# Second layer's modulation beside the down-projections, samples between up-projections, queries beside the norm

## The chip, the cores and the metric

The kernel runs as one program on all 8 cores of one Trainium2 chip. The cores share nothing but the chip's memory: each computes its own part of the batch. The time is the device time in microseconds (us) of the slowest core, and less is better. A core has five engines that each run their own instruction list in order: TensorE (PE in the profile, matrix products), VectorE (DVE), ScalarE (ACT), GpSimd (POOL) and SyncE (SP). In this kernel GpSimd issues the transfers of weights, and SyncE those of inputs and outputs. The engines wait for each other with semaphores, and products go to eight banks of PSUM.

## What is computed

Two layers, for two groups of requests with shared weights: 16 prompt sequences of 2048 tokens, and 32 samples of 16 tokens with cached state. The reference, cut to what the change touches:

```python
mod = (silu(c) @ w_ada + b_ada)                      # w_ada: 1024 x 6144 for each layer
sh1, sc1, g1, sh2, sc2, g2 = split(mod, 6)
h = rms_norm(x, norm_mix) * (1 + sc1) + sh1
proj = h @ w_in                                      # z | xBC | dt | q | k | v, 2056 columns
y_ssd = ssd_mixer(z, silu(conv4(xBC)), softplus(dt)) # chunked scan with decay, gated by silu(z)
q, k = rms_norm(q, q_norm), rms_norm(k, k_norm)      # 8 query heads, 2 key heads of 64
o = banded_sink_attention(q, k, v)                   # window of 128, chunks of 64
x = x + g1 * (concat([y_ssd, o]) @ w_out)
h = rms_norm(x, norm_ffn) * (1 + sc2) + sh2
u, gt = split(causal_conv3(h @ w_up), 2)             # 2 x 2816 columns
x = x + g2 * ((silu(gt) * u) @ w_down)
```

The output holds both groups' results and the new states and caches. Weights are bf16 in the products, converted from f32 by the transfer that loads them.

## The kernel before

Each core has two prompt sequences (indices 0 and 1) and four samples, whose 64 tokens form one narrow tile of index 2. The prompts are cut into tiles of 512 tokens. There are four passes over the sequences; a pass runs both layers, and a layer's stage has a tile of each sequence: key (pass, layer, index). The samples' tile is only in the last pass, behind the other two in each layer. The 16 prompt tiles' jobs, in order, are `mains`.

The mixer of a tile runs beside the MLP of the tile before it. `walk(p, e)` (from line 292) writes one order of parts, and every engine replays that same order with its own functions (`pe_up`, `ac_up`, `dv_up`, `po_up` and so on); an engine without a share in a part skips it. So a part's place in `walk` is its place on each engine. The parts, in the order before:

- `begin`, `vd` (products for v and the step size dt: 32 matmuls of 136 columns), `dt1`; then `xb` 0 to 5: one projection of 8 matmuls of 512 columns (L513) and one convolution of 4 (L525), with `tri`, `acs` and `sel` (running sums of the decay) between. `nst` and `nap` 0 to 7 are the norm ahead of the MLP: statistics, then for each of 8 slices of the model dimension one DVE operation into TMPF (L1042) and one ACTIVATE into HTB (L818). They stand between `xb` 0 and `xb` 2.
- `up` 0 to 21: two up-projections of 8 matmuls each (L764), 16 a step, whose weights WU come in four buffers. They start at `xb` 3, and go on between `z` 0 to 3 (the gate's products, 8 each, L534). `upend` ends the last product on GpSimd and issues the eight loads of output weights from GpSimd.
- `qk` 0 to 5, all behind the last up-projection: for each of four queries and one key 8 products (L567), a square and its sum over a head (L575), ln and exp on ACT (L885, L888), one DVE operation.
- `r` makes a block's decay factors on GpSimd (L1507, twice), then for each of four blocks of 128 tokens `e` (two products of B and C, L586, five transposes, L591, then the decay products, L599), `y4`, `l`, `mt`, `s` (scores), `m`, `o`, with half steps of the down-projection (`dn`, 16 in all, 11 matmuls each, L791) between.
- `wo` 0 to 7: the output projection (L750), beside the next tile's first norm.

```python
            if b == 0:
                e.wait_ge(*on("adtl", j))
...
            for part, w in ((0, ADTH), (1, ADTL)):
```

These lines of `po_r` show what the first pair of factors waits for, beside its place in the order: DVE's low part of the decays.

The modulation table is made by `mod` 0 to 47: a piece is 256 columns of `w_ada`, 16 small products on TensorE, and two DVE operations; the pieces come through three of the WU buffers. Eight pieces stand ahead of the first norm, the other forty between the parts of the first tile's mixer, so that both layers' tables are complete before the first output projection. WIN, the input projection's weights, is loaded with the first eight pieces, and both tiles' inputs are issued at the start. `load_win` reloads WIN for the next stage from half down steps 0 to 7.

In the last pass the MLP of index 1 carries the samples' MLP too: bank 7 (`B_UPS`) holds the samples' up-projection, which DVE copies out. The samples' own mixer is written out at the end of each stage of pass 3, with six half down steps between its parts.

## Time and profile before

| | |
|---|---|
| median of 3 runs | 4074.02 us (4056.15 to 4511.95) |
| the profiled execution | 4047.54 us |
| its span on the slowest core | 4045.6 us (all cores 4013.3 to 4045.6) |
| TensorE busy | 3439.2 us, 85% |
| VectorE | 2264.4 us, 56% |
| ScalarE | 1882.1 us, 47% |
| GpSimd | 1791.5 us, 44% |
| read from memory | 761.38 MB, 193 GB/s over the span |
| chain that ended last | PE 64%, DMA 9%, DVE 9%, ACT 8%, issue 7%, POOL 2% |

The page divides the span in 40 slices, and gives for each the share of busy time in tenths. TensorE's reads `0648999998999899998999999988999768899677`, and the clock that was granted to it `9758999999999999999999999999999879999799`: the weak places are the first slices and some late ones. The chain is followed back from the last instruction, at each step to what released it. A busy share of the whole span is a mean over stages with different limits, so the timeline of a single tile and the windows of a stretch are read beside it. Busy times of TensorE come from modelled ends of its matmuls, and spans on GpSimd are rough.

### The profile page before, as it was taken

What the parts mean: (1) busy time and instruction counts of PE and PEld (TensorE: products, weight loads), DVE (VectorE), ACT (ScalarE), POOL (GpSimd) and SP (SyncE); (2) the same over time, 40 slices, a digit from 0 to 9 for tenths busy, and PEclk for the clock granted to TensorE, in tenths of its full rate; (3) what the DMA queues carried; (4) which work ended last, traced back from release to release, by engine and by line L of the source; (5) the groups of instructions that cost most, each with busy time, mean ns of one, the idle gap of its engine ahead of it and who ended that gap; (6) DMA issues with size and microseconds to landing.
All of it is one profiled execution on the core that took longest, in us unless ns stands there. A gap on an engine that the chain in (4) does not pass through costs nothing.

```text
span 4045.6 us, 62570 instructions; the slowest of 8 cores (4013.3 to 4045.6 us)
## 1 busy us (share of the span) xinstructions
PE 3439.2 (85%) x18172; PEld 1533.3 (38%) x18172; DVE 2264.4 (56%) x4005; ACT 1882.1 (47%) x3901; POOL 1791.5 (44%) x2215
## 2 busy tenths in 40 slices
PE   0648999998999899998999999988999768899677
PEld 0223344443434344443434343433434334343333
DVE  1135656565656566564656565655656438666375
ACT  0215545453636455553636464544546336455342
POOL 3134545444354445453553544454545334345332
PEclk9758999999999999999999999999999879999799
DMA  9894756467656755476656664585656255455365
GB/s 149 94 120 81 123 91 105 79 111 146 105 107 114 121 90 95 79 125 122 114 111 104 109 114 80 92 141 104 114 105 115 41 104 95 68 89 92 50 107 101
DMA packets 206943, 415.39 MB, mean 103 GB/s; under 512 B 33680, under 2 KB 86800, under 8 KB 206608
## 3 DMA queue, kind: packets, MB, share of 16 engines
q0 software_dynamic: 174560, 370.03, 57.3%
q1 hardware_dynamic: 32056, 41.37, 3.4%
q8 instruction: 161, 2.64, 0.3%
q14 instruction: 166, 1.36, 0.1%
HBM read 761.38 MB, written 20.84 MB: 193 GB/s over the span
## 4 chain that ended last, share of the span: by engine, by line
PE 64%; DMA 9%; DVE 9%; ACT 8%; issue 7%; POOL 2%; ACTq 0%; DVEq 0%; SPq 0%; POOLq 0%
PE pp L764 27%; PE pp L791 12%; PE pp L750 5%; DMA WU<-wada 4%; DMA WD<-wdn 4%; PE pp L513 3%; PE pp L534 3%; PE pp L525 2%; PE pp L712 2%; DVE SMP L1328 2%; PE pp L629 1%; PE pp L631 1%; PE pp L567 1%; DVE TMPF L1042 1%; DVE R L1249 1%
## 5 line engine op out<-in xcount | busy, mean ns | idle before, releaser
L764 PE MATMUL pp<-HTB,WU 128*128 128x512 bf16 x5632 | 1241.6, 380 | 3.6 <-DVE HTB L1036 3.6
L764 PEld LDWEIGHTS pp<-HTB,WU 128*128 128x128 bf16 x5632 | 549.2, 98 | 661.6 <-issue 7.7
L791 PE MATMUL pp<-ACTT,WD 128*128 128x512 bf16 x2816 | 680.0, 392 | 43.8 <-DMA WD<-wdn 39.9
L1301 DVE SCALAR_TENSOR_TENSOR R<-pp,VEC,R 128x511 f32<-128x511 f32 x480 | 358.4, 747 | 339.9 <-ACT FH L964 339.9
L960 ACT ACTIVATE R<-pp,VEC 128x512 f32<-128x512 f32 x480 | 373.5, 778 | 272.7 <-PE pp L764 257.3
L1545 POOL TENSOR_TENSOR ACTT<-R 128x512 bf16<-128x512 f32 x240 | 303.1, 1263 | 425.4 <-ACT R L985 341.2
L791 PEld LDWEIGHTS pp<-ACTT,WD 128*128 128x128 bf16 x2816 | 271.4, 100 | 391.8 <-issue 113.6
L1306 DVE SCALAR_TENSOR_TENSOR R<-pp,VEC,R 128x510 f32<-128x510 f32 x480 | 337.0, 744 | 25.3 <-DVE R L1301 0.5
L927 ACT ACTIVATE XBCh<-pp 128x512 f32<-128x512 f32 (+1 forms) x66 | 39.0, 591 | 525.6 <-PE pp L713 525.6
L1528 POOL TENSOR_TENSOR TMPF<-TMPF,SZ 128x512 f32<-128x512 f32 (+1 forms) x66 | 83.3, 1262 | 451.4 <-DVE TMPF L1226 451.4
L1350 DVE SCALAR_TENSOR_TENSOR XT<-pp,MOD,XT 128x512 f32<-128x512 f32 x128 | 96.0, 750 | 321.9 <-PE pp L791 321.7
L1429 POOL DMA_DIRECT2D WU<-wup x352 | 207.9, 591 | 149.7 <-PE pp L764 74.0
L750 PE MATMUL pp<-HTB,WU 128*128 128x512 bf16 (+1 forms) x1152 | 246.6, 376 | 23.3 <-ACT HTB L947 20.3
L513 PE MATMUL pp<-HTB,WIN 128*128 128x512 bf16 (+1 forms) x864 | 223.0, 411 | 23.2 <-DVE DTR L1089 23.2
L960 ACT ACTIVATE ACC<-pp,VEC 128x512 f32<-128x512 f32 x224 | 174.3, 778 | 111.2 <-PE pp L764 101.8
L1301 DVE SCALAR_TENSOR_TENSOR ACC<-pp,VEC,ACC 128x511 f32<-128x511 f32 x224 | 167.0, 746 | 94.5 <-ACT FH L964 94.5
L818 ACT ACTIVATE HTB<-TMPF,MOD 128x512 bf16<-128x512 f32 x256 | 174.5, 721 | 95.3 <-DVE TMPF L1042 93.8
L1507 POOL TENSOR_TENSOR RB<-TRIB,ADTH 128x1024 bf16<-128x1024 bf16 x64 | 123.9, 1935 | 196.6 <-PE pp L599 196.6
L1436 POOL DMA_DIRECT2D WD<-wdn x256 | 145.6, 572 | 115.3 <-PE pp L791 47.2
L1042 DVE SCALAR_TENSOR_TENSOR TMPF<-pp,MOD,XT 128x512 f32<-128x512 f32 x256 | 177.8, 743 | 24.2 <-ACT pp L808 22.0
L1545 POOL TENSOR_TENSOR ACTT<-ACC 128x512 bf16<-128x512 f32 x112 | 141.5, 1263 | 112.4 <-ACT ACC L985 71.8
L1565 POOL TENSOR_TENSOR R<-R,HC 128x4 f32<-128x4 f32 x180 | 35.9, 200 | 345.2 <-DVE R L1301 340.2
(251 smaller groups left out, 5305.4 us busy)
## 6 DMA issues: line engine op xcount, KB each, us to landing
WU<-wup POOLq DMA_DIRECT2D x352, 512.0 KB, 5.9
WD<-wdn POOLq DMA_DIRECT2D x256, 352.0 KB, 6.4
WIN<-win POOLq DMA_DIRECT2D x64, 514.0 KB, 15.4
WU<-wout POOLq DMA_DIRECT2D x128, 256.0 KB, 7.8
WU<-wada POOLq DMA_DIRECT2D x48, 512.0 KB, 10.3
XT<-xT SPq DMA_DIRECT2D x64, 256.0 KB, 5.2
yT<-XT SPq DMA_DIRECT2D x64, 256.0 KB, 3.5
NG<-tv SPq DMA_DIRECT2D x8, 256.0 KB, 3.6
```

Of the source, the lines that this page charges most:

```text
L513: mm = e.matmul(BK[bank][:, :t.NT], lhsT=WIN[:, k, c * 128:(c + 1) * 128], rhs=HTB[:, k, cs], start=k == 0, stop=k == 7)
L750: mm = e.matmul(BK[bank][:, :t.NT], lhsT=w[:, m * 128:(m + 1) * 128], rhs=HTB[:, m, t.c0:t.c0 + t.NT], start=m == 0, stop=m == 7)
L764: mm = e.matmul(BK[bank][:, :], lhsT=WU[f % 4][:, k, u * 128:(u + 1) * 128], rhs=HTB[:, k, t.c0:t.c0 + 512], start=k == 0, stop=k == 7)
L791: mm = e.matmul(BK[bank][:, :t.NT], lhsT=WD[n % NWD][:, fi, :], rhs=src[:, hf * 11 + fi, :], start=hf == 0 and fi == 0, stop=hf == 1 and f ...
L818: e.activation(out=HTB[:, k, t.c0:t.c0 + t.NT], in_=TMPF[k % 3][:, :t.NT], func=AF.Identity, bias=MOD[:, j[1], (kind - 1) * 24 + k, t.seq: ...
L960: e.activation(out=ACC[f % 3][:, u, :], in_=BK[bank], func=AF.Identity, scale=VEC[:, l, col:col + 1], bias=VEC[:, l, 226 + u * 22 + f:227 ...
L1042: e.scalar_tensor_tensor(out=TMPF[k % 3][:, :t.NT], in0=BK[B_N][:, :t.NT], scalar=MOD[:, l, base + 8 + k, t.seq:t.seq + 1], in1=XT[:, k, t ...
L1301: e.scalar_tensor_tensor(out=acc[:, u, 1:512], in0=src[:, u, 0:511], scalar=VEC[:, l, col + 1:col + 2], in1=acc[:, u, 1:512], op0=ALU.mult ...
L1306: e.scalar_tensor_tensor(out=acc[:, u, 2:512], in0=src[:, u, 0:510], scalar=VEC[:, l, col:col + 1], in1=acc[:, u, 2:512], op0=ALU.mult, op ...
L1429: e.dma_start(out=WU[f % 4][:], in_=wup_d[g[1], :, f]).then_inc(*dma("wu%d" % (f % 4), (g, f)))
L1436: e.dma_start(out=WD[n % NWD][:], in_=wdn_d[g[1], :, n % 2, n // 2]).then_inc(*dma("wd%d" % (n % NWD), (g, n)))
L1545: e.tensor_tensor(out=ACTT[:, f, :], in0=ACC[f % 3][:, 0, :], in1=ACC[f % 3][:, 1, :], op=ALU.mult).then_inc(*pool("act", (g, f)))
```

## The change

Four things, all in the order of parts and in what they need:

- **Modulation.** Layer 0's table keeps 24 pieces of 256 columns, in four WU buffers and from a layout in which each partition's row is contiguous (`wada0`). Layer 1's table is made by a new part, `mod1`: 48 pieces of 128 columns, 8 products each, through two buffers (`MODW`) laid over the samples' activations and their scratch; 16 of them stand beside the down-projections of the first MLP, 32 beside those of the second. The second tile's input is loaded after the first norm, WIN after piece 7.
- **Queries.** `qk` 0 to 5 come directly behind `vd`, with two slices of the norm between steps; their scratch (`QT`, `SQ2`) lies over the convolution's input, whose first three columns are therefore set in a new part, `halo`. The gaps between `z` parts carry the up-projections that stood elsewhere.
- **Last pass.** The samples' tile comes first in its stage. Its mixer (`samples`) stands between up-projections of the MLP of the stage before, one or so behind each part; its output projection alternates with that of index 0, and its MLP goes with index 0's. In `pe_up` its small products alternate with the large ones, and need their bank free before the second half.
- **Buffers.** For the samples, MT, PT, XDT and XW (the operands of the scan and the attention) lie in separate places; these lines are left out below.

```diff
-    wada_d = din("wada", [2, 128, 8, 6144])
+    wada0_d = din("wada0", [128, 24, 8, 256])
+    wada1_d = din("wada1", [128, 48, 8, 128])
...
+        MODW = [ACTS[:].rearrange("p f t -> p (f t)")[:, 0:1024].rearrange("p (k n) -> p k n", k=8),
+                SMP[:, 0:512].bitcast(BF16).rearrange("p (k n) -> p k n", k=8)]
...
+        QT = [XBC_[:, i * 1024:(i + 1) * 1024].bitcast(F32) for i in range(2)]
+        SQ2 = [XBC_[:, 2048 + i * 512:2560 + i * 512] for i in range(2)]
...
-        passes[3].append(t)
+        passes[3].insert(0, t)
...
         def walk(p, e):
 
-            todo = iter(range(8, 48))
...
+            todo = iter(range(8, 24))
+            todo1 = iter(range(48))
...
+            def downs_of(g):
+
+                share = {0: 16, 1: 32}.get(mains.index(g), 0)
+                for n in range(16):
+                    p["dn"](e, g, n)
+                    for _ in range(share * n // 16, share * (n + 1) // 16):
+                        p["mod1"](e, next(todo1))
+                    yield n
+
+            def mods(k=1):
+                for n in itertools.islice(todo, k):
...
+            def samples(j, t, ups):
+
+                p["begin"](e, j, t)
+                p["vd"](e, j, t)
+                p["dt1"](e, j, t)
+                take(ups, 1)
+                p["tri"](e, j, t)
+                p["acs"](e, j, t)
+                take(ups, 1)
+                p["sel"](e, j, t)
+                for q in range(6):
+                    p["qk"](e, j, t, q)
+                take(ups, 1)
+                p["halo"](e, j, t)
+                take(ups, 1)
+                for c in range(7):
+                    p["xb"](e, j, t, c)
+                    if c % 3 == 2:
+                        take(ups, 1)
+                p["z"](e, j, t, 0)
+                p["r"](e, j, t, 0)
+                take(ups, 1)
+                for part in ("e", "mt", "s", "m", "o", "y4", "l"):
+                    p[part](e, j, t, 0)
+                    if part != "mt":
+                        take(ups, 1)
+                p["end"](e, j, t)
+                take(ups, 1)
...
+            def mixer(j, t, g):
+
+                n2, ups, downs = (norm2(g), ups_of(g), downs_of(g)) if g is not None else (iter(()), mods(40), iter(()))
+                if (3, j[1], 0) == j:
+                    js = (3, j[1], 2)
+                    ts = tile[js]
+                    p["nsq"](e, js, ts, 1, 0)
+                    take(n2, 40)
+                    p["nst"](e, js, ts, 1)
+                    p["nap"](e, js, ts, 1, 0)
+                    for k in range(8):
+                        p["dgx"](e, js, ts, k)
+                    samples(js, ts, ups)
                 p["begin"](e, j, t)
                 p["vd"](e, j, t)
                 p["dt1"](e, j, t)
                 take(n2, 1)
-                p["xb"](e, j, t, 0)
-                p["tri"](e, j, t)
-                take(n2, 4)
-                p["acs"](e, j, t)
-                p["xb"](e, j, t, 1)
...
-                for c in range(2, 6):
+                for q in range(6):
+                    p["qk"](e, j, t, q)
+                    if q == 0:
+                        p["tri"](e, j, t)
+                        p["acs"](e, j, t)
+                    if q == 1:
+                        p["sel"](e, j, t)
+                    take(n2, 2 if q < 4 else 40)
+                p["halo"](e, j, t)
+                for c in range(6):
                     p["xb"](e, j, t, c)
-                    between(ups, (0, 2, 2, 3)[c - 2])
+                    if c > 1:
+                        take(ups, 2)
                 p["xb"](e, j, t, 6)
                 for b in range(t.nb):
                     p["z"](e, j, t, b)
-                    between(ups, 3)
-                between(ups, 22)
-                for q in range(6):
-                    p["qk"](e, j, t, q)
+                    take(ups, (4, 4, 22, 0)[b] if g is not None else 2)
...
-                    if b:
+                        take(downs, 1)
                         p["l"](e, j, t, b - 1)
...
-                    between(downs)
+                    take(downs, 1)
                     p["m"](e, j, t, b)
-                    between(downs)
+                    take(downs, 1 if b else 2)
                     p["o"](e, j, t, b)
...
-                    if (3, j[1], 1) != j:
-                        between(downs)
+                    take(downs, 1)
+                take(ups, 40)
...
                     p["wo"](e, j, t, d)
+                    if (3, j[1], 0) == j:
+                        p["wo"](e, (3, j[1], 2), tile[3, j[1], 2], d)
...
             for n, j in enumerate(mains):
...
-                if j[:1] + j[2:] == (3, 1):
-                    wout(j, t, None)
-                    p["nst"](e, j, t, 2)
...
-                    p["begin"](e, js, ts)
-                    p["vd"](e, js, ts)
-                    p["dt1"](e, js, ts)
...
+                mixer(j, tile[j], mains[n - 1] if n else None)
+                wout(j, tile[j], mains[n + 1] if n + 1 < len(mains) else None)
...
+        def pe_mod1(e, n):
+            e.wait_ge(*on("mw%d" % (n % 2), n))
+            for r_ in room(B_N):
+                e.wait_ge(*r_)
+            for k in range(8):
+                mm = e.matmul(BK[B_N][:, 0:6], lhsT=MODW[n % 2][:, k, :], rhs=CSB[:, k, :], start=k == 0, stop=k == 7)
+            mm.then_inc(*fill(B_N, "modp1", n))
...
                 bank = 2 * (f % 2) + u
                 for r_ in room(bank):
                     e.wait_ge(*r_)
+                if len(mlp_tiles(g)) > 1 and u:
+                    for r_ in room(B_UPS):
+                        e.wait_ge(*r_)
                 for k in range(8):
+                    if len(mlp_tiles(g)) > 1:
+                        ms = e.matmul(BK[B_UPS][:, u * 64:(u + 1) * 64], lhsT=WU[f % 4][:, k, u * 128:(u + 1) * 128],
+                                      rhs=HTB[:, k, 1024:1088], start=k == 0, stop=k == 7)
                     mm = e.matmul(BK[bank][:, :], lhsT=WU[f % 4][:, k, u * 128:(u + 1) * 128], rhs=HTB[:, k, t.c0:t.c0 + 512],
                                   start=k == 0, stop=k == 7)
+                if len(mlp_tiles(g)) > 1 and u == 0:
+                    ms.then_inc(*fill(B_UPS, "ups", (g, f)))
                 mm.then_inc(*fill(bank, "up", (g, f, u)))
-            if len(mlp_tiles(g)) > 1:
-                for r_ in room(B_UPS):
-                    e.wait_ge(*r_)
-                for u in range(2):
-                    for k in range(8):
-                        mm = e.matmul(BK[B_UPS][:, u * 64:(u + 1) * 64], lhsT=WU[f % 4][:, k, u * 128:(u + 1) * 128],
-                                      rhs=HTB[:, k, 1024:1088], start=k == 0, stop=k == 7)
-                mm.then_inc(*fill(B_UPS, "ups", (g, f)))
...
-                e.activation(out=TMPF[q % 2][:, :NT], in_=BK[B_QS][:, :NT], func=AF.Ln, scale=1.0 / 64, bias=EPS).then_inc(
+                e.activation(out=QT[q % 2][:, :NT], in_=BK[B_QS][:, :NT], func=AF.Ln, scale=1.0 / 64, bias=EPS).then_inc(
...
+        def dv_mod1(e, cc):
+            e.wait_ge(*on("modp1", cc))
+            o, p_ = MOD[:, 1, cc, :], BK[B_N][:, 0:6]
+            if cc // 8 in (1, 4):
...
         def po_mod(e, n):
-            if n < 8:
-                e.dma_start(out=WIN[:, n, :], in_=win_d[0, :, n, :]).then_inc(*dma("win%d" % n, (0, 0)))
-            if n + 3 < 48:
+            if n + 4 < 24:
                 e.wait_ge(*on("modp", n))
-                load_mod(e, n + 3)
-            if n == 47:
+                load_mod(e, n + 4)
+            if n == 7:
+                for k in range(8):
+                    e.dma_start(out=WIN[:, k, :], in_=win_d[0, :, k, :]).then_inc(*dma("win%d" % k, (0, 0)))
+            if n == 23:
                 for d in range(8):
                     load_wo(e, mains[0], d)
+                for m in range(2):
+                    load_mod1(e, m)
 
         def load_mod(e, n):
-            l, piece = n // 24, n % 24
-            e.dma_start(out=WU[n % 3][:], in_=wada_d[l, :, :, piece * 256:(piece + 1) * 256]).then_inc(*dma("wu%d" % (n % 3), ("mod", n)))
+            e.dma_start(out=WU[n % 4][:], in_=wada0_d[:, n]).then_inc(*dma("wu%d" % (n % 4), ("mod", n)))
+
+        def load_mod1(e, n):
+            e.dma_start(out=MODW[n % 2], in_=wada1_d[:, n]).then_inc(*dma("mw%d" % (n % 2), n))
+
+        def po_mod1(e, n):
+            if n + 2 < 48:
+                e.wait_ge(*on("modp1", n))
+                load_mod1(e, n + 2)
...
         def load_wo(e, j, d):
             slot, w = wo_slot(d)
             if j == mains[0]:
-                if d < 6:
-                    e.wait_ge(*on("modp", 45 + d // 2))
+                e.wait_ge(*on("modp", 20 + d // 2))
...
         def load_win(e, pi, l, k):
             pp = stages[stages.index((pi, l)) - 1]
-            e.wait_ge(*on("qk", (pp + (last_tile(pp[0]),), 4)))
+            e.wait_ge(*on("xb", (pp + (1,), 5)))
+            e.wait_ge(*on("z", (pp + (1,), 3)))
             e.dma_start(out=WIN[:, k, :], in_=win_d[l, :, k, :]).then_inc(*dma("win%d" % k, (pi, l)))
...
         def po_wo(e, j, t, d):
             if t.sample or j == wo_last(j):
-                g = j[:2] + (min(j[2], 1),)
+                g = j[:2] + (j[2] % 2,)
...
-            for ti in range(2):
-                for d in range(8):
-                    load_x(e, 0, ti, d)
+            for d in range(8):
+                load_x(e, 0, 0, d)
+            e.wait_ge(*on("ns", ((0, 0, 0), 1)))
+            for d in range(8):
+                load_x(e, 0, 1, d)
```

Three places in the orders, on the engines that wait there. The names: `pp` is PSUM, `HTB` the normed input, `WIN` the input projection's weights, `WU` up weights, `XBCh` the convolution's input, `SZ` the silu of the gate.

TensorE in the mixer of a middle tile, from the products of v. Before:

```order
L502 MATMUL pp<-WIN,HTB 128x136 x32
L489 MATMUL pp<-R,ONESB 128x512 x8
L513 MATMUL pp<-HTB,WIN 128x512 x8
L543 MATMUL pp<-ADT,TRI 128x32
L513 MATMUL pp<-HTB,WIN 128x512 x8
L525 MATMUL pp<-XBCh,SZ 128x512 x4
L557 MATMUL pp<-ACS,SELV 128x32
L513 MATMUL pp<-HTB,WIN 128x512 x8
L525 MATMUL pp<-XBCh,SZ 128x512 x4
L513 MATMUL pp<-HTB,WIN 128x512 x8
L525 MATMUL pp<-XBCh,SZ 128x512 x4
```

and now:

```order
L519 MATMUL pp<-WIN,HTB 128x136 x32
L506 MATMUL pp<-R,ONESB 128x512 x8
L584 MATMUL pp<-HTB,WIN 128x512 x8
L560 MATMUL pp<-ADT,TRI 128x32
L584 MATMUL pp<-HTB,WIN 128x512 x8
L592 MATMUL pp<-XBCh,BLK 128x512
L574 MATMUL pp<-ACS,SELV 128x32
L584 MATMUL pp<-HTB,WIN 128x512 x8
L592 MATMUL pp<-XBCh,BLK 128x512
L584 MATMUL pp<-HTB,WIN 128x512 x8
```

The queries (L584, with their head sums, L592) stand where projections and convolutions (L513, L525) stood.

TensorE from the last up-projections to the first decay products. Before:

```order
L764 MATMUL pp<-HTB,WU 128x512 x96
L567 MATMUL pp<-HTB,WIN 128x512 x16
L575 MATMUL pp<-TMPF,BLK 128x512
L567 MATMUL pp<-HTB,WIN 128x512 x8
L575 MATMUL pp<-TMPF,BLK 128x512
L567 MATMUL pp<-HTB,WIN 128x512 x8
L575 MATMUL pp<-TMPF,BLK 128x512
L567 MATMUL pp<-HTB,WIN 128x512 x8
L575 MATMUL pp<-TMPF,BLK 128x512 x2
L586 MATMUL pp<-R 128x128 x2
L591 MATMUL pp<-IDB,R 128x128 x5
L599 MATMUL pp<-RB,LSTR 128x512 x4
```

and now:

```order
L551 MATMUL pp<-WIN,HTB 128x512 x8
L787 MATMUL pp<-HTB,WU 128x512 x96
L551 MATMUL pp<-WIN,HTB 128x512 x8
L603 MATMUL pp<-R 128x128 x2
L608 MATMUL pp<-IDB,R 128x128 x5
L616 MATMUL pp<-RB,LSTR 128x512 x4
```

The four queries and the key are gone from between them; z of the last block (L551) and the first block's products and transposes (L603, L608) are left.

GpSimd at that same place, from the last products to the first state (`ACTT` is the MLP's activations, `RB` the decay factors, `HT_0` the state). Before:

```order
L1545 TENSOR_TENSOR ACTT<-ACC 128x512
L1545 TENSOR_TENSOR ACTT<-R 128x512
L1445 DMA WU<-wout 128x1024 x8
L1507 TENSOR_TENSOR RB<-TRIB,ADTH 128x1024
L1507 TENSOR_TENSOR RB<-TRIB,ADTL 128x1024
L1521 TENSOR_TENSOR HT_0<-HT_0,DECSEL 128x256
```

and now:

```order
L1591 TENSOR_TENSOR ACTT<-R 128x512 x2
L1591 TENSOR_TENSOR ACTT<-ACC 128x512
L1591 TENSOR_TENSOR ACTT<-R 128x512
L1490 DMA WU<-wout 128x1024 x8
L1553 TENSOR_TENSOR RB<-TRIB,ADTH 128x1024
L1553 TENSOR_TENSOR RB<-TRIB,ADTL 128x1024
```

The last product, eight loads of output weights and the two factors stand in a row as before; only line numbers moved.

## Rows read from the trace of the kernel before

**Rows 1.** The page's first line.
```profile
span 4045.6 us, 62570 instructions; the slowest of 8 cores (4013.3 to 4045.6 us)
```

**Rows 2.** Windows: stretch, engines' busy time, TensorE's granted clock, DMA share, GB/s.
```profile
8.00:60.00 52.00, 2.83 (x80) 2.54 (x80) 11.28 (x48) 3.13 (x5) 9.95 (x14) 1.00 1.09 188
...
222.00:287.00 65.00, 26.91 (x355) 15.09 (x357) 17.24 (x55) 6.60 (x14) 23.55 (x25) 0.50 1.22 148
...
3236.00:3316.00 80.00, 44.33 (x346) 25.16 (x346) 26.49 (x91) 23.73 (x61) 35.48 (x44) 0.65 0.58 99
```

**Rows 3.** Timeline of TensorE, a middle tile: start, us, what, idle before.
```profile
1441.62 2.60 PE L502 MATMUL pp<-WIN,HTB 128*128 128x136 bf16 x32
...
1448.99 3.48 PE L513 MATMUL pp<-HTB,WIN 128*128 128x512 bf16 x8 [1.94 <-DVE DTR L1089]
...
1465.72 4.48 PE L764 MATMUL pp<-HTB,WU 128*128 128x512 bf16 x20
...
1554.65 3.62 PE L567 MATMUL pp<-HTB,WIN 128*128 128x512 bf16 x16
...
1563.08 1.89 PE L567 MATMUL pp<-HTB,WIN 128*128 128x512 bf16 x8 [1.20 <-DVE R L1159]
...
1570.20 0.59 PE L599 MATMUL pp<-RB,LSTR 128*128 128x512 bf16 x2
...
1660.44 2.68 PE L502 MATMUL pp<-WIN,HTB 128*128 128x136 bf16 x32
```

**Rows 4.** Timeline of TensorE: where last-pass tiles start.
```profile
2779.55 2.68 PE L502 MATMUL pp<-WIN,HTB 128*128 128x136 bf16 x32
...
3236.43 1.19 PE L502 MATMUL pp<-WIN,HTB 128*64 128x136 bf16 x8 [3.92 <-DVE R L1063]
...
3316.16 3.62 PE L502 MATMUL pp<-WIN,HTB 128*128 128x136 bf16 x32 [4.87 <-DVE XT L1276]
```

**Rows 5.** Timeline, last MLP: two steps on TensorE, then ACT, then DVE.
```profile
3923.03 3.62 PE L764 MATMUL pp<-HTB,WU 128*128 128x512 bf16 x16
...
3928.73 3.62 PE L764 MATMUL pp<-HTB,WU 128*128 128x512 bf16 x16
...
3924.79 0.76 ACT L960 ACTIVATE R<-pp,VEC 128x512 f32<-128x512 f32 x1
...
3927.95 0.17 DVE L1321 COPY CFS<-pp 128x16 f32<-128x16 f32 x1
```

**Rows 6.** Timeline of TensorE, the first tile.
```profile
102.89 3.87 PE L502 MATMUL pp<-WIN,HTB 128*128 128x136 bf16 x32 [9.25 <-ACT HTB L818]
...
288.11 0.28 PE L586 MATMUL pp<-R 64*128 64x128 bf16 x1
...
322.65 2.72 PE L750 MATMUL pp<-HTB,WU 128*128 128x512 bf16 x6 [1.14 <-ACT HTB L947]
```

**Rows 7.** Timeline of GpSimd between the last up-projection and the decay.
```profile
1558.48 1.26 POOL L1545 TENSOR_TENSOR ACTT<-R 128x512 bf16<-128x512 f32 x1 [1.49 <-ACT R L985]
...
1559.68 4.30 POOL L1445 DMA_DIRECT2D WU<-wout  x8
...
1563.93 1.97 POOL L1507 TENSOR_TENSOR RB<-TRIB,ADTH 128x1024 bf16<-128x1024 bf16 x1
```

**Rows 8.** Groups, 400 to 3200 us: busy us, mean ns, idle before.
```profile
L1042 DVE SCALAR_TENSOR_TENSOR TMPF<-pp,MOD,XT 128x512 f32<-128x512 f32 x192 | 133.8, 743 | 3.7 <-ACT pp L808 1.7 <-DVE ADTL L1125 1.6 <-ACT HTB L818 0.2
...
L818 ACT ACTIVATE HTB<-TMPF,MOD 128x512 bf16<-128x512 f32 x192 | 131.2, 721 | 76.0 <-DVE TMPF L1042 74.8 <-PE pp L513 1.2
...
L888 ACT ACTIVATE TMPF<-TMPF 128x512 f32<-128x512 f32 x65 | 40.9, 630 | 6.3 <-ACT TMPF L885 0.4
...
L885 ACT ACTIVATE TMPF<-pp 128x512 f32<-128x512 f32 x65 | 38.6, 594 | 0.6 <-issue 0.5
```

**Rows 9.** Timeline of TensorE after a longer wait.
```profile
1675.76 0.61 PE L557 MATMUL pp<-ACS,SELV 128*128 128x32 f32 x2 [3.75 <-ACT R L846]
1676.18 3.60 PE L513 MATMUL pp<-HTB,WIN 128*128 128x512 bf16 x8
```

More of the change, by code:

```diff
@@ L249, in mlp_tiles @@
         def mlp_tiles(g):
-            return [tile[g]] + ([tile[3, g[1], 2]] if g[0] == 3 and g[2] == 1 else [])
+            return [tile[g]] + ([tile[3, g[1], 2]] if g[0] == 3 and g[2] == 0 else [])
         def norm_job(g):
@@ L1459, in po_nsq @@
                 if kind == 1 and j in job_before:
[L1460 removed]
+                    jj, tt = job_before[stage_first[j[:2]] if i == 0 else j]
                     e.wait_ge(*on("gated", (jj, tt.nb - 1)))
[L1462 to L1463 removed]
             for k in range(8) if t.sample else (d,):
```

260 lines of the change are left out of this document (110 added, 150 removed).

## The prediction

> **What bounds the kernel now.** I read the windows first, then TensorE's timeline, then the other engines where TensorE waits. The span of 4045.6 us [rows 1] has three different parts. In the opening the DMA engines are full while TensorE waits for pieces of the modulation table: 188 GB/s from 8 to 60 us, 148 GB/s from 222 to 287 us, TensorE at half clock (0.50) [rows 2]. In the middle a tile takes 218.8 us (1441.62 to 1660.44), nearly all of it TensorE work, except at two joints: before the first up-projection (24.1 us from the start of v) and between the last up-projection and the first decay product (15.6 us, 1554.65 to 1570.20) [rows 3]. In the last pass the samples' tile is a serial chain, 79.7 us from its start to the next tile's, with TensorE busy 44 of 80 us, at 0.65 of its clock [rows 2, 4]; and the up-projections that carry samples come every 5.70 us though their 16 large products take 3.62 [rows 5].
>
> **Opening.** Removed: 24 of 48 table pieces of 512 KB before the first output projection; moved: tile 1's input behind the first norm, WIN behind piece 7. Before the first v the queues then carry 12 pieces, WIN and one tile's input, 12.6 MB. At 188 GB/s that is 67 us, at 148 GB/s 85 us [rows 2], from 8 us on: v at about 82 instead of 102.9. The mixer of tile 0 took 219.8 us (102.89 to 322.65) [rows 6]. Now: 7 us to the first query product, 18 for the queries (15.6 at the joint, part at half clock [rows 3]), 15 for three projections and two convolutions at half clock, 42 for the rest with 16 pieces between (12 come from HBM at 3 to 3.5 us each), 10 of waiting for GpSimd at the first decay (below), and 60 for four blocks (two blocks and the end took 34.5, 288.11 to 322.65, with two pieces less now [rows 6]). 152 in all, end at 234: **−88 us**. Ends: −73 at 148 GB/s all through, −105 if everything runs at 188.
>
> The old pieces had rows of 1 KB, the new ones 8 KB, and I take 165 GB/s for these, between the two rates. The Trainium skill (DMA: Bandwidth & Descriptors, Specifications) has transfers at line rate from 512 bytes on; by that the layout gains nothing, and the sum would be 11 us more. No row here separates the two.
>
> **Second layer's pieces.** Added beside the first two MLPs' down-projections: 48 pieces of 256 KB, with 8 small products, one DVE operation and one GpSimd issue each. TensorE's own part is 8 products of 6 columns, some 0.3 us, 14 us in all: the lower end. But a piece is asked for only when the piece two before is used, behind GpSimd's 3.9 us of decay factors [rows 7], and TensorE, in order, waits for it before the next block's work. In the first such stage WIN (4.2 MB), down weights (4.2), output weights (2.1) and 4.2 MB of pieces make 14.6 MB, 88 us at 165 GB/s. From 5 us after its last up-projection to its output projection a tile gives them 84 (105.8 from 1554.65 to 1660.44, less 5 and less some 17 of projection [rows 3]), and the pieces are asked for last: +20. In the second, 0.87 MB per down step takes 5.3 us against steps of 4.5 (75 us of blocks by 16), and both buffers are refilled only after use, some 7 us: 16 times 2.8, +45. **+65 us.** Upper end: 48 full waits of 2.7 us, +130.
>
> **Queries first.** This touches 11 tiles with nothing else changed. Before, the queries (9.7 us of TensorE work) stood after the up-projections, and hid two things: the drain of the last product and GpSimd's preparation. Now they stand beside the norm, where ACT and DVE, not TensorE, are the chain. One query step is now two norm tiles and one query: DVE 0.74, ACT twice 0.72, square and ln 0.59 each, exp 0.63, DVE 0.74 again, together 4.7 us [rows 8], each waiting for the one before, because both engines are in order. The first query product starts 7.4 us after v [rows 3]; 2.4 to its square, four steps 19, the last key 2, then three projections and two convolutions, less 1.3 that overlap: first up-projection at 36.4, not 24.1. Up to the last up-projection TensorE has one projection and one convolution more (2.6), and z of block 3 less (1.7), beside the 88.9 us it had [rows 3]: 89.8.
>
> At the other joint only z of block 3 (8 products, 1.7) and the transposes (some 0.9) are left. GpSimd must still end the last product (1558.48 + 1.26), issue 8 output weights (4.30) and make both decay factors (2 x 1.9): ready at 1567.75, 13.1 us after the last up-projection [rows 3, 7]. So decay starts at 36.4 + 89.8 + 13.1 = 139.3 after v, against 128.6: +10.7. What is late next is the clock: after a wait of 3.75 us 8 products took 3.60 us, and 1.89 after a wait of 1.20 [rows 3, 9], the lower of its two levels, 1.2 GHz. Two such bursts now, of 5 us work together, lose up to 5. I take +14 a tile, **+154 us**. Upper end 20 a tile. Lower end: norm and queries overlap fully (30.3 to the first up) and GpSimd is ready in time (−10.5): −6 a tile.
>
> The Trainium skill (TensorE: Matmul & The Clock Gate, HAM oscillation) has bursts between waits fall to half clock again and again; by it all of the queries and both bursts would be slow, 16 a tile, 22 us more. The trace shows full speed behind the short waits and half speed behind the long one, so I stay between.
>
> **Last pass.** From v of its first tile (2779.55) to the end were 1266 us [rows 1, 4]. Now: four tiles at 218.8, 875. The two of index 1 have the joints, 28. The samples' mixer between up-projections twice: its TensorE work 22 us (44 busy, less four down steps of some 12, the rest at 0.65 of the clock [rows 2]), its own norm and start 12, and 15, my estimate, for chains of its small operations that 14 up-projections between them don't fill: 49 each, 98; ends 22 and 80 (all of the old stage). The MLP of tile 0 with samples: in the old order the samples' small product of step f+1 followed the large one; in the new one it is interleaved, and the one PSUM bank of the samples must be free before step f+1 starts at all. That bank is freed by DVE's copy, which ends 3.3 us after ACT's centre operation starts (3924.79 to 3928.12) [rows 5]. A step is 3.9 (3.5 and the small products) + 0.1 + 3.3 + 0.1 = 7.4 us, 22 of them 163 instead of 90 with the projections between hidden; with norm and down +75 a tile, 150; ends 28 (what the old order cost there) and 80. The last MLP has no samples: norm 13, 22 x 3.46, 38 down, output and waits 8, 135. Sum 1286: **+20 us**; ends −110 and +80.
>
> **Sum** against the profiled execution's 4047.5 us: −88 + 65 + 154 + 20 = +151, **4198 us**. The median of the runs shown, 4074, is 0.7% above that execution; I forecast its kind. Two per cent of either side, which is about what can be told from no change, is 3967 to 4128.
>
> **Rivals.**
> 1. *Faster: the queries really hide.* If ACT and DVE run the norm and query streams without waiting for each other, and GpSimd's factors come in time, a tile costs −6 (−66), and the samples gain 60 by the removed serial stages: −88 + 65 − 66 − 60 = −149, 3899. It decides where a query step costs under 2.5 us. For it: 79.7 us of mostly idle TensorE go. Against: both engines' orders alternate within each step, and 13.1 us of GpSimd follow the last up. Chance 0.14.
> 2. *About even.* The joints cost only 5 a tile (+55) because the drain is shorter without queries behind it, and the samples' step stays at 5.7 us, with the gain of 40: −88 + 65 + 55 − 40 = −8, 4040. Chance 0.22.
> 3. *Pieces wait each time.* The second layer's pieces cost their upper end (+130), all else as forecast: 4263. For it: the opening's pieces were waited for while the DMA engines were full [rows 2]; against: two buffers, and less other traffic. Chance 0.14.
> 4. *The change doesn't do what it says* (the pieces are loaded late enough to hold back the second layer's norm): the order has all 16 that the norm needs before it, so no more than rival 3.
>
> **Numbers.** The forecast has 0.50, with its own range 4125 to 4290 from the terms' ends taken together not all at once. Slower by over 2%: forecast and rival 3, 0.64; within 2%: rival 2, 0.22; faster: rival 1, 0.14. The range 4030 to 4290 leaves out rival 1 and some of rival 3's top.
>
> **What would show it.** First output projection at about 234, not 323. In the first two MLPs waits of TensorE for the table, 50 us or more. In each tile of the middle: first up-projection 36 us after v, waits of ACT for DVE in the query steps, and a wait of about 10 us at the first decay product for GpSimd's factors; tiles of 230 to 236 us. In the last pass samples' steps of 7.4 us, waiting for DVE's copy, and a last MLP without them at 3.5. If tiles stay at 219, or samples' steps at 5.7, those steps are wrong, and the kernel would be even or faster.

## The result and the profile after

The change makes the kernel slower: 4392.0 us median (4388.45 to 4556.87, 4 runs), 1.080 times before, 95% interval 1.074 to 1.086. The profiled execution took 4388.7 us, against 4047.5 before: +341, where +151 was forecast. The time lies above the range's upper end of 4290. In ratios, and wherever two kernels are compared here, executions in which one die's cores ran at a lower clock are left out; where a kernel has no other, the cores of its undisturbed die are compared.

The page's first line and TensorE's share, to be read against [rows 1] and 85%:

```profile
span 4387.2 us, 62720 instructions; the slowest of 8 cores (4359.6 to 4387.2 us)
...
PE 3564.0 (81%) x18172; PEld 1555.7 (35%) x18172; DVE 2244.1 (51%) x4005; ACT 1854.5 (42%) x3881; POOL 1769.8 (40%) x2223
```

The same 18172 matmuls are busy for 125 us more, since a part of them now runs at half clock (mean granted clock 0.906, before 0.940). The other 217 us are TensorE's idle time. Its waits by line and releaser (sum, times, longest, in us) say for whom:

```profile
PE pp L616 <- POOL RB L1553: 155.2, 16, 10.9
PE pp L785 <- DVE CFS L1357: 125.2, 42, 3.7
PE pp L592 <- ACT XBCh L902: 70.2, 32, 4.3
PE pp L584 <- DVE WDEC L1173: 50.2, 16, 3.6
```

The first is the first decay product of each tile, waiting for GpSimd's factors, as forecast. The second is the samples' up-projections. The third and fourth are the head sums and the queries beside the norm.

The starts of tiles give the time of each part. TensorE, starts of the first tiles (answering [rows 6]), of a middle tile and the next, of the samples' tile and of the two tiles behind it (answering [rows 3, 4]):

```profile
87.21 2.99 PE L519 MATMUL pp<-WIN,HTB 128*128 128x136 bf16 x25 [3.86 <-DMA WIN<-win]
...
245.98 2.63 PE L519 MATMUL pp<-WIN,HTB 128*128 128x136 bf16 x32
...
508.17 2.60 PE L519 MATMUL pp<-WIN,HTB 128*128 128x136 bf16 x32
...
792.28 2.60 PE L519 MATMUL pp<-WIN,HTB 128*128 128x136 bf16 x32
...
2480.44 2.60 PE L519 MATMUL pp<-WIN,HTB 128*128 128x136 bf16 x32
...
2717.23 2.63 PE L519 MATMUL pp<-WIN,HTB 128*128 128x136 bf16 x32
...
2985.52 1.19 PE L519 MATMUL pp<-WIN,HTB 128*64 128x136 bf16 x8 [3.92 <-DVE HTB L1063]
...
3090.57 2.06 PE L519 MATMUL pp<-WIN,HTB 128*128 128x136 bf16 x32
...
3273.16 2.65 PE L519 MATMUL pp<-WIN,HTB 128*128 128x136 bf16 x32 [0.95 <-DVE XT L1312]
```

Before, the same starts of the first four tiles were 102.89, 339.84, 558.16 and 772.51. So, in differences of the profiled executions:

| Part | forecast | measured | how |
|---|---|---|---|
| opening, to the second tile's v | −88 | −94 | 245.98 − 339.84 |
| second layer's pieces | +65 | +77 | the two tiles take 262.2 and 284.1, before 218.3 and 214.4; less 18.2 each for the queries |
| queries first, 11 tiles | +154 | +201 | 8 middle tiles take 240.6 on average, before 222.3; that difference times 11 |
| last pass | +20 | +157 | what is left of 341 |

The joints of a middle tile, 2480.44 to 2717.23, on TensorE:

```profile
2505.63 0.38 PE L592 MATMUL pp<-XBCh,BLK 128*128 128x512 bf16 x1 [1.22 <-ACT XBCh L902]
2510.30 0.58 PE L592 MATMUL pp<-XBCh,BLK 128*128 128x512 bf16 x1 [4.30 <-ACT XBCh L902]
...
2520.50 7.07 PE L787 MATMUL pp<-HTB,WU 128*128 128x512 bf16 x32
...
2612.28 0.45 PE L608 MATMUL pp<-IDB,R 128*128 128x128 bf16 x5
2623.66 1.86 PE L616 MATMUL pp<-RB,LSTR 128*128 128x512 bf16 x4 [10.93 <-POOL RB L1553]
...
2630.94 4.47 PE L808 MATMUL pp<-ACTT,WD 128*128 128x512 bf16 x11
...
2643.42 2.55 PE L808 MATMUL pp<-ACTT,WD 128*128 128x512 bf16 x11
```

The first up-projection starts 40.1 us after v (forecast 36.4; in the tile ahead, 2240.96 to 2480.44, it starts after 37.3), the first decay product 143.2 after v (139.3), behind a wait of 10.93. Behind that wait 11 down-projections take 4.47 us instead of 2.55: half clock. The timeline's waits in this tile sum to 29.7 us, and 207.1 are left; before, a middle tile (2332.24 to 2551.08) had 15.2 and 203.6. The windows (columns as in [rows 2]) of the whole tile and of a stretch around the samples' up-projections in the last pass:

```profile
2480.44:2717.23 236.79, 207.06 (x987) 89.72 (x986) 132.43 (x213) 110.50 (x224) 105.18 (x131) 0.94 0.50 83
...
3312.00:3510.00 198.00, 133.77 (x780) 60.22 (x777) 88.52 (x224) 74.73 (x209) 47.30 (x82) 0.84 0.30 49
```

GpSimd at the second joint (answering [rows 7]): product, eight loads, two factors, one behind the other, ready at 2623.41.

```profile
2614.12 1.26 POOL L1591 TENSOR_TENSOR ACTT<-R 128x512 bf16<-128x512 f32 x1 [1.49 <-DVE GSB L1202]
2615.32 4.32 POOL L1490 DMA_DIRECT2D WU<-wout  x8
2619.59 1.97 POOL L1553 TENSOR_TENSOR RB<-TRIB,ADTH 128x1024 bf16<-128x1024 bf16 x1
2621.45 1.96 POOL L1553 TENSOR_TENSOR RB<-TRIB,ADTL 128x1024 bf16<-128x1024 bf16 x1
```

The up-projections with samples (L785 the small, L787 the large product), where a wait ends and what follows it:

```profile
3320.21 0.19 PE L785 MATMUL pp<-HTB,WU 128*128 128x64 bf16 x1 [3.59 <-DVE CFS L1357]
...
3320.45 0.19 PE L785 MATMUL pp<-HTB,WU 128*128 128x64 bf16 x1
...
3321.02 0.61 PE L787 MATMUL pp<-HTB,WU 128*128 128x512 bf16 x1
...
3321.50 0.61 PE L787 MATMUL pp<-HTB,WU 128*128 128x512 bf16 x1
...
3337.22 0.19 PE L785 MATMUL pp<-HTB,WU 128*128 128x64 bf16 x1 [3.59 <-DVE CFS L1357]
...
3346.62 0.19 PE L785 MATMUL pp<-HTB,WU 128*128 128x64 bf16 x1 [1.05 <-DVE CFS L1357]
```

TensorE waits 3.59 us for DVE's copy out of the samples' bank. Some 0.7 us after it goes on, the pair of products that took 0.24 us takes 0.48, for 3.3 us: the granted clock from 3321.0 to 3324.2 is 0.50, and 1.00 from 3312.5 to 3320, so it has fallen from the higher to the lower of its two levels, 2.4 to 1.2 GHz. From the first product of the first step to the end of the last, the 22 steps take 194.0 us in the first layer (3312.54 to 3506.50) and 184.4 in the second (3953.98 to 4138.4).

### The profile page after: what moved, and what is told of

It reads as the page before. It is cut to its first block, busy times and chain, and to the rows that moved or that the text cites. A ratio compares the mean times of both kernels' runs of the same rounds, so it can differ in the third digit from the quotient of the medians.

```text
span 4387.2 us, 62720 instructions; the slowest of 8 cores (4359.6 to 4387.2 us)
## 1 busy us (share of the span) xinstructions
PE 3564.0 (81%) x18172; PEld 1555.7 (35%) x18172; DVE 2244.1 (51%) x4005; ACT 1854.5 (42%) x3881; POOL 1769.8 (40%) x2223
## 4 chain that ended last, share of the span: by engine, by line
PE 64%; DMA 8%; DVE 8%; issue 8%; ACT 7%; POOL 4%; DVEq 0%; ACTq 0%; POOLq 0%; SPq 0%
PE pp L787 28%; PE pp L808 12%; PE pp L530 4%; PE pp L767 4%; DMA WD<-wdn 3%; PE pp L584 3%; PE pp L646 2%; PE pp L648 2%; PE pp L542 2%; POOL RB L1553 1%; PE pp L729 1%; PE pp L551 1%; DMA SMP<-wada 1%; DMA WU<-wada 1%; DVE R L1342 1%
## 5 line engine op out<-in xcount | busy, mean ns | idle before, releaser
L787 PE MATMUL pp<-HTB,WU 128*128 128x512 bf16 x5632 | 1330.9, 393 | 9.1 <-ACT HTB L835 8.1
L787 PEld LDWEIGHTS pp<-HTB,WU 128*128 128x128 bf16 x5632 | 565.3, 101 | 717.2 <-issue 101.4
L808 PE MATMUL pp<-ACTT,WD 128*128 128x512 bf16 x2816 | 699.1, 401 | 36.4 <-DMA WD<-wdn 31.1
L584 PE MATMUL pp<-HTB,WIN 128*128 128x512 bf16 (+1 forms) x720 | 189.2, 415 | 81.3 <-DVE WDEC L1173 50.2
L767 PE MATMUL pp<-HTB,WU 128*128 128x512 bf16 (+1 forms) x1152 | 239.5, 368 | 18.4 <-ACT HTB L963 18.4
L785 PE MATMUL pp<-HTB,WU 128*128 128x64 bf16 x704 | 148.7, 211 | 125.2 <-DVE CFS L1357 125.2
L530 PE MATMUL pp<-HTB,WIN 128*128 128x512 bf16 (+1 forms) x864 | 213.8, 401 | 20.7 <-DVE R L1192 16.5
L1236 DVE TENSOR_TENSOR R<-R,GSB 128x512 bf16<-128x512 bf16 x128 | 134.2, 1088 | 150.9 <-ACT R L916 150.6
L616 PE MATMUL pp<-RB,LSTR 128*128 128x512 bf16 (+1 forms) x264 | 83.0, 446 | 155.2 <-POOL RB L1553 155.2
```

Of the source, the lines that this page charges most:

```text
L530: mm = e.matmul(BK[bank][:, :t.NT], lhsT=WIN[:, k, c * 128:(c + 1) * 128], rhs=HTB[:, k, cs], start=k == 0, stop=k == 7)
L584: mm = e.matmul(BK[bank][:, :t.NT], lhsT=WIN[:, k, 768 + q * 128:896 + q * 128], rhs=HTB[:, k, cs], start=k == 0, stop=k == 7)
L767: mm = e.matmul(BK[bank][:, :t.NT], lhsT=w[:, m * 128:(m + 1) * 128], rhs=HTB[:, m, t.c0:t.c0 + t.NT], start=m == 0, stop=m == 7)
L785: ms = e.matmul(BK[B_UPS][:, u * 64:(u + 1) * 64], lhsT=WU[f % 4][:, k, u * 128:(u + 1) * 128], rhs=HTB[:, k, 1024:1088], start=k == 0, st ...
L787: mm = e.matmul(BK[bank][:, :], lhsT=WU[f % 4][:, k, u * 128:(u + 1) * 128], rhs=HTB[:, k, t.c0:t.c0 + 512], start=k == 0, stop=k == 7)
L808: mm = e.matmul(BK[bank][:, :t.NT], lhsT=WD[n % NWD][:, fi, :], rhs=src[:, hf * 11 + fi, :], start=hf == 0 and fi == 0, stop=hf == 1 and f ...
```

## Experiments

The kernels below are the changed kernel with one edit, unless it is said otherwise.

**small_behind**: the samples' products stand behind the large ones again, and the step ends with them.

```diff
-                    if len(mlp_tiles(g)) > 1:
-                        ms = e.matmul(BK[B_UPS][:, u * 64:(u + 1) * 64], ...
+            if len(mlp_tiles(g)) > 1:
+                for r_ in room(B_UPS):
+                    e.wait_ge(*r_)
+                for u in range(2):
+                    for k in range(8):
+                        mm = e.matmul(BK[B_UPS][:, u * 64:(u + 1) * 64], ...
```

> The changed kernel, but the samples' 16 small up-projections of a step stand behind its 16 large ones again, so the bank is needed only then. Theory (the bank of the samples is asked for at the start of a step, and TensorE waits 3.65 us for DVE's copy and then runs at half clock): the 22 steps go from 198 and 188 us to 22 x 5.7 = 125 each, so the kernel gives back some 130 us, to about 4260. Rival (the chain from small product over ACT to DVE's copy is itself what sets the pace, wherever the small products stand): less than 40 us, 4350 or more.

Measured: 4265.5 in one execution, −123. The theory holds. The 22 steps take 118 us each time instead of 194 and 184, 142 less; the kernel is only 123 faster, and 8 of the difference are lost ahead of the samples' v (2993.7 against 2985.5). The copy is not waited for in the first steps and for some 1.6 us in later ones, 32.6 us in all instead of 125.2:

```profile
3339.27 3.62 PE L781 MATMUL pp<-HTB,WU 128*128 128x512 bf16 x16
3342.72 0.63 PE L789 MATMUL pp<-HTB,WU 128*128 128x64 bf16 x16
...
3396.05 0.63 PE L789 MATMUL pp<-HTB,WU 128*128 128x64 bf16 x16 [1.62 <-DVE CFS L1357]
```

**factors_early**: the first pair of decay factors ahead of most up-projections.

```diff
                 for b in range(t.nb):
                     p["z"](e, j, t, b)
+                    if b == 2:
+                        p["r"](e, j, t, 0)
                     take(ups, (4, 4, 22, 0)[b] if g is not None else 2)
-                p["r"](e, j, t, 0)
```

> The changed kernel, but the first block's decay factors stand on GpSimd ahead of the up-projections of the third gate product, so they are ready long before the decay products. Theory (the eight loads and two factors behind the last product are the wait of 9.7 us per tile, 155 us in all, and half clock behind it costs 3 more): about -200 us, 4190. Rival (the last product, DVE or ACT is late next, so that only half comes back): -80 us, 4310.

Measured: 4313.3, −75; ratio to before 1.064 (1.061 to 1.067). The rival holds. The wait for GpSimd is gone, and ACT is late next. TensorE, and ACT at the same place:

```profile
2558.00 0.59 PE L617 MATMUL pp<-RB,LSTR 128*128 128x512 bf16 x2 [1.39 <-ACT SZ L871]
2561.01 0.40 PE L647 MATMUL pp<-R 64*128 64x512 bf16 x1 [2.42 <-ACT R L917]
...
2564.98 4.06 PE L809 MATMUL pp<-ACTT,WD 128*128 128x512 bf16 x11
```

```profile
2558.97 1.28 ACT L917 ACT_TABLE_LOAD   x1 [1.12 <-POOL ACTT L1592]
2560.27 1.09 ACT L917 ACTIVATE R<-pp 128x512 bf16<-128x512 f32 x2
```

ACT's first exponential of the block writes where the MLP's last product is still read, so it waits for GpSimd's product (1.12 us), and then loads a table (1.28). The 11 down-projections behind still take 4.06 us. So of 10.9 us some 7 come back in a tile: the 8 middle ones take 233.2 on average, 240.6 in the changed kernel.

**queries_behind**: the prompt tiles' queries behind the last up-projection, norm and first projections as before.

```diff
+                p["halo"](e, j, t)
+                p["xb"](e, j, t, 0)
...
+                    take(ups, (3, 3, 3, 22)[b] if g is not None else 2)
+                for q in range(6):
+                    p["qk"](e, j, t, q)
```

> The changed kernel, but the queries and the key of the prompt tiles stand behind the last up-projection again, and the norm and first convolutions as before; pieces, samples and buffers as changed. Theory (18.3 us in each of 15 tiles, 11 of them measured): -275 us, to about 4117. Rival (the tiles in the first two stages and in the last pass are bound by pieces and samples' steps and do not give it back): -150 us, 4240.

Measured: 4168.2, −220; ratio 1.029 (1.026 to 1.032). A middle tile is back at 219.3 us (2331.78 to 2551.12), with 15.5 of waits. The full −275 did not come: as in the rival, the last pass gave less than its four tiles' share: from the samples' v to the end 1367.5 us against 1401.7, so the queries of its four tiles cost 34 us there, 8.5 each, with the waits for the samples' copy about unchanged (127.2 against 125.2). The 8 middle tiles gave 16.2 each. This edit and **small_behind** together account for the whole loss, below.

**before_mod**: the kernel before with the modulation part alone.

```diff
+            def dn(g, x):
+                p["dn"](e, g, x)
+                share = {0: 16, 1: 32}.get(mains.index(g), 0)
+                for _ in range(share * x // 16, share * (x + 1) // 16):
+                    p["mod1"](e, next(todo1))
```

> The kernel before with the modulation part alone: 24 pieces for layer 0, 48 small ones for layer 1 beside the down-projections of the first two MLPs, inputs and WIN later. Theory (opening -94, pieces +77, both read as differences of tile starts): -17 us against before, ratio 0.996. Rival (the pieces cost so much only because the joint of the queries stands in the same tiles): -60 us or more, ratio 0.985.

Measured: 4047.3 at the fastest, against 4055.3 for the fastest of before. The sign is the theory's; there is no interval, so the size of the sum stays open. The two parts can be read in the trace of an undisturbed core: the starts of the second, third and fourth tile's v are

```profile
244.32 2.61 PE L527 MATMUL pp<-WIN,HTB 128*128 128x136 bf16 x32
...
489.62 2.60 PE L527 MATMUL pp<-WIN,HTB 128*128 128x136 bf16 x32
...
755.51 2.68 PE L527 MATMUL pp<-WIN,HTB 128*128 128x136 bf16 x32
```

So the opening gives 96 us (339.84 − 244.32), and the two tiles with pieces take 245.3 and 265.9, 79 more than before, though the queries stand behind the up-projections here. The rival is out: the pieces cost as much without the queries' joint in the same tile.

**both_back**: the edits of small_behind and queries_behind together; left of the change are the pieces, the samples' new place and the buffers.

> The changed kernel with two parts taken back: the prompt tiles' queries behind the last up-projection, and the samples' small up-projections behind the large ones. Left are the pieces, the new place of the samples and the buffers. Theory (the two costs are separate and add: -220 and -125): 4043, ratio to before 0.997. Rival (the samples' mixers between up-projections cost by themselves, and the two savings overlap): 4085 or more, ratio 1.007.

Measured: ratio 0.9945 (0.992 to 0.997), fastest 4022.4. The theory holds, and somewhat more came than the sum (4388 − 123 − 220 = 4045). From the twelfth tile's v (2541.41) plus one tile of 219 to the end of the span, 4030.2, are 1270 us, and before 1276: without the interleaved products the samples' new place as a whole gives 6 us, which two single executions don't tell from nothing. That its mixer loses some 20 us of what it could give, **samples_whole** shows.

**queries_between**: as both_back, with one step of up-projections behind each query part, and the first factors early. In the last pass the queries of index 1 go through other banks, as the samples' up-projections hold bank 7.

```diff
                 for q in range(6):
                     p["qk"](e, j, t, q)
+                    take(ups, 1 if g is not None else 0)
+                p["r"](e, j, t, 0)
```

> As the kernel with both parts taken back, but the queries stand between up-projections, one step of up-projections after each, and the first decay factors ahead of the last gate products. Theory (a middle tile idles 15 us, and about 8 of them lie at the queries and the first decay product, which up-projections now cover): -8 in 15 tiles, -120, about 3925, ratio 0.967. Rival (ACT's operations of a query and its table loads, and DVE's fourth operation in a step that leaves it 0.5 us, push the up-projections' own chain past 3.46 us): 4040 or more, ratio 0.996.

Measured: 4138.4 at the fastest, 116 more than both_back. The rival's sign, and worse than its number. A middle tile takes 228.3. ACT changes its table for every query and back for every step, 14 loads in a middle tile against 4 in both_back. One query and one step together keep ACT busy for 6.5 us (2508.16 to 2514.67), while their products take TensorE some 5.3 (3.46 and 1.89). At the end of the up-projections the same wait for ACT is back, longer:

```profile
2511.51 1.28 ACT L1013 ACT_TABLE_LOAD   x1
...
2514.67 1.28 ACT L914 ACT_TABLE_LOAD   x1
...
2518.02 1.28 ACT L1013 ACT_TABLE_LOAD   x1
```

```profile
2516.71 0.38 PE L602 MATMUL pp<-XBCh,BLK 128*128 128x512 bf16 x1 [2.44 <-ACT XBCh L914]
...
2528.54 5.30 PE L791 MATMUL pp<-HTB,WU 128*128 128x512 bf16 x16 [2.40 <-DVE R L1354]
...
2553.03 0.58 PE L656 MATMUL pp<-R 64*128 64x512 bf16 x1 [5.69 <-ACT R L928]
...
2557.18 3.59 PE L818 MATMUL pp<-ACTT,WD 128*128 128x512 bf16 x11
```

**norm_first**: `take(n2, 40)` ahead of the queries instead of 2 between.

> The changed kernel, but all eight slices of the second norm stand ahead of the queries instead of two between query steps. Theory (both are chains of ACT and DVE, and one behind the other leaves TensorE idle for their sum; the alternation overlaps them): +8 in each of 11 tiles, +100, 4490. Rival (the alternation in the order of ACT and DVE is what costs, since each query operation waits behind a norm operation): -4 a tile, 4340.

Measured: the cores of the undisturbed die spanned 4367 to 4386, and 4366 to 4387 in the changed kernel. Neither: no change. A middle tile takes 239.1 (2238.07 to 2477.22; 239.5 there), and its first up-projection starts 36.8 us after v (37.3 there). The norm's chain and the queries' have the same length one behind the other as alternating, so the order of ACT and DVE is not the cause; what is left, though not tested by itself, is that TensorE has nothing else there.

**samples_alone**: `samples(js, ts, iter(()))`, no up-projections between the samples' parts.

> The changed kernel, but no up-projections stand between the parts of the samples' mixer; all stand behind it. Theory (the stage of the samples takes 56.6 us beyond its 14 up-projections now, and took 68 beyond its down-projections before, when nothing else stood there): +11 for each of two, +22, 4410. Rival (the up-projections cover their full share of the chain of small operations): +60 or more, 4450.

Measured: the cores of the undisturbed die spanned 4350 to 4360, against 4360 to 4376 in the changed kernel, −12 on average; over all three executions with such a die it is −8. Neither; the sign is the other way, if anything. The samples' mixer takes 47.7 us by itself (48 to 51 on other cores and in the second layer), and the 14 up-projections between its parts covered less than nothing (105.1 less 14 x 3.46 is 56.6, and 53.3 in the second layer):

```profile
2978.11 1.19 PE L519 MATMUL pp<-WIN,HTB 128*64 128x136 bf16 x8 [3.92 <-DVE HTB L1063]
...
3025.84 3.85 PE L519 MATMUL pp<-WIN,HTB 128*128 128x136 bf16 x32
...
3256.14 2.75 PE L519 MATMUL pp<-WIN,HTB 128*128 128x136 bf16 x32 [0.77 <-ACT HTB L835]
```

The third line ends the tile of index 0, here with all its 22 steps: 230.3 us, 11.5 over the 218.8 of before.

**pieces_unloaded**: both_back, where only the first two of layer 1's pieces are loaded, so that its table and the output are not the reference's.

```diff
-            if n + 2 < 48:
-                e.wait_ge(*on("modp1", n))
-                load_mod1(e, n + 2)
+            pass
```

> The kernel with both parts taken back, and of the second layer's 48 pieces only the first two are loaded; the others use what lies in the two buffers, so the second layer's table is not the reference's. Theory (in that kernel the two tiles with pieces take 248.6 and 269.7 us, against 218.8, and 35 us of their waits are for the pieces' transfers, with half clock behind them): -50, to about 3975. Rival (the products' own time, their single bank and DVE's operation are most of the price): -20, 4005.

Measured: 3975.1, −47: the theory. The two tiles take 221.8 and 235.8 us, 61 less than in both_back (248.6 and 269.7), so the price of the loading lies between the two readings.

**pieces_even**: both_back with `share = {0: 24, 1: 24}`.

> The kernel with both parts taken back, and 24 pieces beside the down-projections of each of the first two MLPs instead of 16 and 32. Theory (each piece costs its own wait, 1.6 us, wherever it stands): no change, 4025. Rival (two pieces in one half step wait for the buffers that were asked for just before, so that pairs cost more; 16 pairs become 8 and 8): -12, 4012.

Measured: 4028.1 at the fastest, 4022.4 in both_back: no change, the theory. The two tiles take 515.5 us together, there 518.3. A piece costs the same wherever it stands.

**samples_whole**: both_back with samples_alone's edit.

> The kernel with both parts taken back, and no up-projections between the parts of the samples' mixer. Theory (the samples' stage takes 47.7 us by itself and 56.6 beyond its 14 up-projections, twice 9): -15, to about 4008. Rival (what is saved there is lost in the mixer that follows, with fewer up-projections between its parts than it had room for): 0, 4025.

Measured: the cores of the undisturbed die spanned 3977 to 4007, those of both_back 3996 to 4030: −19 to −23, and −17 to −21 over all executions. The theory holds, and a little more came.

**three_buffers**: samples_whole, with a third buffer for the pieces.

```diff
+        MOD2 = [CFS_[:, 0:320].bitcast(BF16).rearrange("p (k n) -> p k n", k=5),
+                ACTS[:].rearrange("p f t -> p (f t)")[:, 1024:1408].rearrange("p (k n) -> p k n", k=3)]
...
-                load_mod1(e, n + 2)
+                load_mod1(e, n + 3)
```

> The kernel with both parts taken back, no up-projections between the samples' parts, and a third buffer for the second layer's pieces (laid over the samples' convolution state and the rest of their activations). Theory (some 35 us of the two tiles with pieces are waits for a piece that was asked for two pieces earlier; asked for three earlier, half of them go, and the samples' part gives some 15 to 23): -35 against the kernel with both parts taken back, about 3990, ratio to before 0.985. Rival (the transfers are bound by the DMA engines' rate and not by when they are asked for, so only the samples' part comes): -15, 4010.

Measured: 3988.4 to 3992.7, ratio 0.9854 (0.9836 to 0.9872): the theory, and a kernel that beats both. The two tiles take 241.6 and 256.3 us, in both_back 248.6 and 269.7. TensorE's waits in 236 to 760 us:

```profile
PE pp L499 <- DMA ACTS<-wada: 14.6, 6, 4.5
PE pp L499 <- DVE MOD L1044: 13.2, 10, 4.3
...
PE pp L499 <- DMA SMP<-wada: 6.6, 4, 2.0
```

Waits for transfers fell from 34.1 (17.5 and 16.6 in both_back) to 21.2. The wait for DVE, whose operation must empty the one bank before the next piece, stays where it was (12.9 and 13.2) and is now the second.

## Why the prediction failed, point by point

**Opening** (−88, measured −94): right. The first output projection starts at 229, forecast 234. v starts at 66 us rather than 82, but waits for WIN's parts until 87 (the row of 87.21).

**Second layer's pieces** (+65, measured +77): near in both tiles (+20 and +45 forecast, +26 and +52 measured), and right in its main part. In the two tiles TensorE waits 42.6 us for the table, where 50 or more was the sign: 31.3 for transfers, and 11.3 for DVE to empty the one bank, which the sum did not have. pieces_unloaded prices the loading at 47 to 61 us; the rest is the products, the bank and the clock.

**Queries first** (+154, measured +201): the mechanism was right at both joints, and the term was too small. The wait at the decay product was forecast at the right place, for the right engine and to 0.3 us (13.4 after the last up-projection against 13.1). Mis-sized was the front joint, by 3.7 us in the tile shown (0.9 in the one ahead), and the clock: 3.3 us were put down for both waits together, and the blocks behind the second alone, from the decay to the next v, take 93.6 instead of 90.2. Together 18.3 a tile on average, against 14. The Trainium skill (TensorE: Matmul & The Clock Gate, HAM oscillation) has bursts between waits fall to half clock; 207.1 us of work where 203.6 stood is what the trace shows of it, and with that rule's 16 a tile the term would have been nearer.

**Last pass** (+20, measured +157): this is the failed step. Two of its terms were far too small, and a third was left out.
- *The steps with samples.* The wait was found (3.3 us forecast, 3.65 measured), but a step was put at 7.4, 163 us in all, as if TensorE kept its clock behind each wait. In the trace it does not: a step that follows a wait of 3.65 runs partly or all at half clock, and steps come every 7.7 to 10.3 us: 194.0 and 184.4 us, +52 over the forecast for the two layers. The clock was put into the queries' term and left out of this one. small_behind shows the price of the interleaving whole: 123 us.
- *The samples' mixers.* Forecast 49 each. Measured 14.6 for norm and start (2970.9 to 2985.5) and 56.6 in the mixer, 71, and 14.9 and 53.3, 68, in the second layer: +41 for two. The sum took for granted that up-projections between short parts cover their chains; samples_alone shows that they cover none of it. They stand in order on ACT and DVE too; that the parts of the chain wait behind them there fits this, but was not tested apart.
- *Two tiles left out.* The sum gave "the two of index 1" the joints' price and forgot those of index 0, which have the same order. It cost less than in the middle: with the 14 steps that stand in the samples' mixers (48.4 us) these tiles take 231.0 and 224.9 instead of 218.8, +18. By queries_behind the queries of all four tiles cost 34 us, and 28 were put down for two.

52 + 41 + 18 = 111 of the 137 that were missing. The other 26 are spread: the tiles of index 1 outside these steps take 154.6 and 149.9 us, where the sum had 144.8 (+15), the tile ahead of the pass 7 more than its fellows, and the last MLP 138 instead of 135. No run tests these apart.

**Rivals**: rival 1 (queries hide) is out; norm_first and queries_between show that they hide neither beside the norm nor between up-projections. Rival 2's steps of 5.7 us came only with small_behind. Rival 3 (pieces, +130) is out. Slower by over 2%, to which the prediction gave 0.64, came; the number and its range did not hold it.

## What to carry to other kernels

Work that TensorE does between the end of one pipeline and the start of the next is not idle filler: here four queries and a key behind the last up-projection covered the drain of the MLP's last product, GpSimd's queue and ACT's table load at once, and taking away one of these waits (factors_early) uncovered the next. A wait of some 3.6 us in every step costs more than itself: price the clock in every term that adds such a wait, not only in one. And when one order is replayed on all engines, look whether a short chain placed between long steps is really covered: putting it by itself (samples_whole) was some 20 us faster.

## What the runs showed that was not expected

Changing ACT's table in turn costs 1.28 us each time, twice per query step. 116 us in all separate queries_between from both_back, this and the later wait of 5.69 us together; no run takes the two apart. And with two buffers asked for two pieces ahead, the loading of a 256 KB piece costs 1 to 1.3 us (47 to 61 for 46 pieces) however the pieces are spread; a third buffer gave 20 us in the two tiles of pieces, spreading them evenly nothing.
